# Hybrid DeltaNet and forgetting-attention layer: beta applied on the source side, the triangular inverse loaded in parts, z tiles last, attention keys loaded in blocks

**Profiler page.** The page is one execution under the profiler, slowest core; times in us unless marked ns, Lnnn a source line. Parts: engine busy times, 40 slices in busy tenths (PEclk is TensorE's granted clock), DMA queues, the critical chain, the costliest instruction groups (busy, mean ns, idle before and its releaser), DMA issues.

```text
span 782.0 us, 10726 instructions; the slowest of 8 cores (761.5 to 782.0 us)
## 1 busy us (share of the span) xinstructions
PE 702.5 (90%) x3842; PEld 587.4 (75%) x3842; DVE 487.7 (62%) x767; ACT 305.3 (39%) x730; POOL 131.7 (17%) x107
## 2 busy tenths in 40 slices
PE   5999899999999969699699999976699899899894
PEld 3888778888888858588588888745477788787783
DVE  5756477867777848414687997896244445346455
ACT  1024535746736737311223233244243444455440
POOL 0112102512413322230000000300000000223043
PEclk9999999999999989899899999998699899899998
DMA  8917531752871865976633424877345768956301
GB/s 210 293 33 162 142 109 40 165 162 79 181 184 51 157 147 98 177 185 210 150 107 108 134 68 142 193 188 216 124 122 167 171 146 268 269 149 194 109 0 54
DMA packets 91641, 114.64 MB, mean 147 GB/s; under 512 B 32036, under 2 KB 64036, under 8 KB 89508
## 3 DMA queue, kind: packets, MB, share of 16 engines
q1 hardware_dynamic: 91076, 110.29, 55.2%
q10 hardware_dynamic: 512, 3.67, 1.3%
HBM read 77.62 MB, written 36.31 MB: 146 GB/s over the span
## 4 chain that ended last, share of the span: by engine, by line
PE 25%; DVE 9%; DMA 8%; SPq 3%; issue 3%; POOL 1%; ACT 1%; POOLq 0%; DVEq 0%; ACTq 0%
PE bank L868 10%; PE bank L907 4%; DVE inv_tmp L1552 3%; DMA chain_vb<-dram_g_vb 3%; DVE inv_X L1556 3%; DMA att_K<-dram_k_lo 2%; DMA dram_g_XT<-inv_N 2%; PE bank L832 2%; PE bank L892 1%; PE bank L928 1%; PE bank L934 1%; PE bank L893 1%; SPq L616 1%; DMA dram_k_lo<-ring 1%; PE bank L941 1%
## 5 line engine op out<-in xcount | busy, mean ns | idle before, releaser
L868 PE MATMUL bank<-x_hi,w_hi 128*128 128x512 f32 (+2 forms) x608 | 232.7, 383 | 17.7 <-DVE w_lo L1563 8.2
L868 PE MATMUL bank<-x_hi,w_lo 128*128 128x512 f32 (+2 forms) x608 | 226.0, 372 | 0.0
L868 PE MATMUL bank<-x_lo,w_hi 128*128 128x512 f32 (+2 forms) x608 | 225.6, 371 | 0.0
L868 PEld LDWEIGHTS bank<-x_hi,w_hi 128*128 128x128 f32 x608 | 116.5, 192 | 37.2 <-DVE w_lo L1563 8.8
L868 PEld LDWEIGHTS bank<-x_hi,w_lo 128*128 128x128 f32 x608 | 116.2, 191 | 20.0
L868 PEld LDWEIGHTS bank<-x_lo,w_hi 128*128 128x128 f32 x608 | 116.6, 192 | 17.3
L1493 DVE SCALAR_TENSOR_TENSOR conv_acc<-conv_u,constants,conv_acc 128x512 f32<-128x512 f32 (+1 forms) x108 | 89.3, 827 | 24.7 <-ACT conv_acc L1196 22.1
L1358 ACT ACTIVATE att_p<-bank,constants 128x256 f32<-128x256 f32 (+1 forms) x128 | 59.0, 466 | 59.4 <-PE bank L893 50.1
L907 PE MATMUL bank<-att_p,att_v 128*128 128x256 f32 (+1 forms) x256 | 80.7, 399 | 0.0
L1552 DVE TENSOR_TENSOR inv_tmp<-inv_N,inv_X 128x63 f32<-128x63 f32 (+31 forms) x63 | 55.4, 880 | 2.6 <-DVE ring L1474 0.2
L1556 DVE TENSOR_TENSOR inv_X<-inv_X,inv_tmp 128x63 f32<-128x63 f32 (+31 forms) x63 | 55.6, 883 | 2.2
(11 more groups left out here) (177 smaller groups left out, 1067.1 us busy)
## 6 DMA issues: line engine op xcount, KB each, us to landing
w_raw<-in_w SPq DMA_DIRECT2D x31, 512.0 KB, 4.9
x_raw<-in_xT SPq DMA_DIRECT2D x14, 512.0 KB, 14.2
att_K<-dram_k_hi SPq DMA_DIRECT2D x10, 512.0 KB
dram_k_hi<-ring SPq DMA_DIRECT2D x16, 256.0 KB, 6.4
dram_k_lo<-ring SPq DMA_DIRECT2D x16, 256.0 KB, 6.5
dram_g_vb<-conv_vb SPq DMA_DIRECT2D x16, 256.0 KB, 4.7
conv_grow<-dram_gates SPq DMA_DIRECT2D x16, 256.0 KB, 6.7
conv_brow<-dram_gates SPq DMA_DIRECT2D x16, 256.0 KB, 7.2
```

The lines of the kernel that those rows point to most:

```text
L868: mm = pe.matmul(banks[bank_of(s)][:, 0:width_of(s)], w[t % 2][:, k * P:(k + 1) * P], x_cut(x, s, k), start=(k == 0 and n == 0), stop=(k = ...
```

**Timings so far.**

| quantity | value |
|---|---|
| median of 3 runs | 790.8 us (782.85 to 791.56) |
| the profiled execution | 783.82 us |
| its span, slowest core | 782.0 us (cores 761.5 to 782.0) |
| mean granted clock, that core | 0.957 |
| TensorE busy | 702.5 us, 90% of the span |
| VectorE, ScalarE, GpSimd busy | 487.7, 305.3, 131.7 us |
| DMA moved | 114.64 MB, mean 147 GB/s |

**Task.**

```python
qkv_a, z_a, beta_a, dec_a, q_b, k_b, v_b, z_b, f_b = split(x @ w_in)
# group A: gated delta rule
q, k, v = split(silu(causal_conv4(qkv_a)))
q = q * rsqrt(sum(q*q) + 1e-6) * 128**-0.5 ; k = k * rsqrt(sum(k*k) + 1e-6)
beta = sigmoid(beta_a) ; g = -exp(a_log) * softplus(dec_a + dt_bias) ; gc = cumsum(g in chunk)
lmat = strict_lower((k*beta) @ k.T * exp(gc_c - gc_s))
value, kcd = solve(I + lmat, [v*beta, k*beta*exp(gc)])
for each chunk:
    v_new = value - kcd @ S
    o = (q*exp(gc)) @ S + (q @ k.T * decay) @ v_new
    S = S * exp(g_last) + (k * exp(g_last - gc)).T @ v_new
y_a = rmsnorm(o) * gdn_norm_w * silu(z_a)
# group B: forgetting attention
y_b = softmax(q_b @ k_b.T / 8 + cum_q - cum_k, causal) @ v_b * silu(z_b)
out = layernorm(2**0.25 * x + concat(y_a, y_b) @ w_out)
```

**Change tried.** Beta multiplies the source position instead of the target: DT is scaled by the beta column of its own partition (gcol), vb no longer by beta, kend by beta as well, bexp no longer. The beta rows (conv_brow), a 256 KB broadcast load for each of 16 blocks, are gone, and their buffer (DTown) takes the product of the last block of a head, from which dt_dram is stored. The triangular matrix N is loaded in four parts, each in a slot of its own, and the inverse begins one slot sooner. Tiles zb 0 and fv 3 change places, so that the four zb tiles come last, and the maxima of head 0 and the transposes of v lie between the matmuls of these slots. Attention keys of heads 2 to 7 are loaded and copied in blocks of 512. The first x loads, the reload of the inverse, the own rows and the output weights have new places, the reciprocal is written to PSUM, and TensorE has a few matmuls ahead of the first product.

```diff
-            ("fv", 1), ("za", 0), ("za", 1), ("fv", 2), ("za", 2), ("za", 3), ("zb", 0), ("fv", 3), ("zb", 1), ("zb", 2), ("zb", 3)])
+            ("fv", 1), ("za", 0), ("za", 1), ("fv", 2), ("za", 2), ("za", 3), ("fv", 3), ("zb", 0), ("zb", 1), ("zb", 2), ("zb", 3)])
...
-INV_FIRST = INV_LOAD + 2
+INV_FIRST = INV_LOAD + 1
+N_PARTS = 4
...
-    return [place[min(TURN * (i + 1), INV_STEPS) - 1] + 1 for i in range(N_TURNS)]
+    last = [place[min(TURN * (i + 1), INV_STEPS) - 1] for i in range(N_TURNS)]
+    return [s + (2 if s >= END else 1) for s in last]
...
-            put(first + 7 + i * 3 // 4, ("max", h, i // NB, i % NB))
+            put(first + 4 + i * 5 // 4, ("max", h, i // NB, i % NB))
...
-EARLY_AT = {N_SLOTS - 2: [("max", 0, 0, i) for i in range(NB)], N_SLOTS - 1: [("max", 0, 1, i) for i in range(NB)],
-            N_SLOTS: [("v", 0, blk) for blk in range(NB)], N_SLOTS + 1: [("row", 0)]}
+EARLY_MAX = [("max", 0, a, i) for a in range(QCH) for i in range(NB)]
+EARLY_AT = {N_SLOTS - 3: EARLY_MAX[0:2], N_SLOTS - 2: EARLY_MAX[2:5], N_SLOTS - 1: EARLY_MAX[5:], N_SLOTS: [("v", 0, blk) for blk in range(NB)], N_SLOTS + 1: [("row", 0)]}
...
-OWN_LOAD, OUT_LOAD, OUT_SPLIT, OUT_STEP = 72, 76, 90, 5
+OWN_LOAD, OWN_MASK, OUT_LOAD = 44, 84, 50
+OUT_SPLIT_AT = (87, 91, 103, 107)
+INV_RELOAD = 21
...
+    def DT_beta(m):
+        return DTown if BLOCKS_M[m][1] == NB - 1 else DT[m % DTS]
...
                 for half, landed in enumerate((x_landed, x_more_landed)):
+                    if k < XS - 1:
+                        sp.wait_ge(x0_landed[2 * (k - 1) + half], 16)
...
             for b in range(NB):
+                if b > 1:
+                    sp.wait_ge(x0_landed[0], 16)
...
-            for k in range(1, XS - 1):
+            for k in range(1, XS):
                 load_x(k)
...
-            def load_brow(m):
-                h, b = BLOCKS_M[m]
-                if m >= 1:
-                    sp.wait_ge(DTb_ready, m)
-                sp.dma_start(brow, gates_dram[BETA + h:BETA + h + 1, b * BLOCK:(b + 1) * BLOCK].broadcast_to([P, BLOCK])
-                             .rearrange("p (i t) -> p i t", t=P)).then_inc(brow_landed, 16)
...
+            def load_keys_block(h, b):
+                i, cut = h % 2, slice(b * BLOCK, (b + 1) * BLOCK)
+                sp.wait_ge(scores_ready, NCH * (h - 2) + PER * (b + 1))
+                for dst, part in ((K1[i][0:FD, cut], "hi"), (K1[i][FD:, cut], "lo")):
+                    sp.dma_start(dst.bitcast(F32), paired[part][h][:, cut]).then_inc(keys_block[i][b], 16)
...
+                if INV_LOAD <= s < INV_LOAD + N_PARTS:
+                    if s == INV_LOAD:
+                        prepass_stored(sp)
+                    i = s - INV_LOAD
+                    rows = slice(i * HALF // N_PARTS, (i + 1) * HALF // N_PARTS)
+                    sp.dma_start(N3[:, rows, :], LD_dram.rearrange("f h c s t -> (f h c) s t")[:, rows, :]).then_inc(x_landed[i], 16)
...
-                        if b == NB - 1:
-                            sp.wait_ge(DT_ready, m + 1)
-                            sp.dma_start(dt_dram[:, h, :].rearrange("p (i t) -> p i t", t=P), DT[m % DTS][:, PER - QCH:, :])\
-                              .then_inc(dt_stored, 16)
                     if s == sk + 6:
                         store_block("kT", kT[m % 2], m, kT_ready, 2)
-                        if m + 1 < N_M:
-                            load_brow(m + 1)
+                        if b == NB - 1:
+                            sp.wait_ge(DTb_ready, m + 1)
+                            sp.dma_start(dt_dram[:, h, :].rearrange("p (i t) -> p i t", t=P), DT_beta(m)[:, PER - QCH:, :])\
+                              .then_inc(dt_stored, 16)
...
-                if un == NCH:
+                if un == INV_RELOAD:
                     sp.wait_ge(inv_stored, 32)
...
+            def keep_warm(n):
+                for i in range(n):
+                    pe.matmul(banks[7][:, 0:ROWS], ring[0][:, 0:P], ring[0][:, 0:ROWS], start=True, stop=True)
+            pe.wait_ge(kdec_arg, 1)
+            keep_warm(5)
...
                         pool.wait_ge(DT_ready, m + 1)
-                        pool.wait_ge(brow_landed, 16 * (m + 1))
-                        if b == NB - 1:
-                            pool.wait_ge(dt_stored, 16 * (h + 1))
-                        pool.tensor_tensor(DT[m % DTS], DT[m % DTS], brow, ALU.mult).then_inc(DTb_ready, 1)
+                        pool.wait_ge(cols_ready, 4)
+                        if b == NB - 1 and h > 0:
+                            pool.wait_ge(dt_stored, 16 * h)
+                        pool.tensor_tensor(DT_beta(m), DT[m % DTS], wide(gcol[:, PER * b:PER * (b + 1), h], P), ALU.mult).then_inc(DTb_ready, 1)
...
-                if un == NCH:
+                if un == CHAIN_FIRST - 4:
                     pool.wait_ge(inv_stored, 32)
                     pool.memset(S, 0.0).then_inc(chain_zeroed, 1)
...
-                if un == INV_STORE - 1:
+                if un == INV_STORE:
                     act.wait_ge(inv_steps, 2 * INV_STEPS)
...
-                        dve.tensor_tensor(vb[m % 2], four(B_VG), wide(gcol[:, cut, h], P), ALU.mult).then_inc(vb_ready, 1)
+                        dve.tensor_scalar(vb[m % 2], four(B_VG), 0.5, None, ALU.mult).then_inc(vb_ready, 1)
...
+                if j % (HALF // N_PARTS) == 0:
+                    i = j * N_PARTS // HALF
+                    dve.wait_ge(x_landed[i], N_BEFORE[i] + 16)
```

More of the change, by code:

```diff
@@ L305, in build @@
                 + [(n, BLOCK) for n in ("sq", "kn", "vb0", "vb1", "kend0", "kend1", "kT0", "kT1", "DT0", "DT1", "DT2", "DT3",
-                                        "grow0", "grow1", "acc", "brow")])
+                                        "grow0", "grow1", "acc", "DTown")])
     u = [pre[f"u{i}"] for i in range(3)]
@@ L312, in chunks @@
         return ap.rearrange("p (i t) -> p i t", t=P)
-    sq, kn, brow = chunks(pre["sq"]), chunks(pre["kn"]), chunks(pre["brow"])
+    sq, kn, DTown = chunks(pre["sq"]), chunks(pre["kn"]), chunks(pre["DTown"])
     vb, kend, kT, grow = ([chunks(pre[f"{n}{i}"]) for i in range(2)] for n in ("vb", "kend", "kT", "grow"))
@@ L348, in build @@
                + [("v0", NCH * 3 * FD), ("v1", NCH * 3 * FD)] + [(f"wo_raw{i}", D_MODEL) for i in range(WO - 1)]
-               + [(n, ROWS) for n in ("rec0", "rec1", "gate_rec0")], rounded)
+               + [("gate_rec0", ROWS)], rounded)
     K1, K2 = ([A1[f"{n}_{i}"] for i in range(2)] for n in ("K1", "K2"))
@@ L354, in build @@
     v_feat = A1["v_feat"]
-    rec, gt = [A2["rec0"], A2["rec1"]], [A2["gate_rec0"], A1["gate_rec1"]]
+    gt = [A2["gate_rec0"], A1["gate_rec1"]]
     Y = place("y", RING_BASE, KT * ROWS).rearrange("p (k t) -> p k t", t=ROWS)
@@ L420, in build @@
         "gap_ready DT_ready DTb_ready g_done LT_ready sqq_ready ssq_done qe_ready")
[L421 removed]
+    grow_landed = sems("grow_landed", 2)
     stored = {"vb": sems("stored_vb", 2), "kend": sems("stored_kend", 2), "kT": sems("stored_kT", 2), "LT": sems("stored_LT", DTS)}
     q_stored, dt_stored = sem("q_stored"), sem("dt_stored")
[L424 to L425 removed]
+    X_set, inv_steps, XT_turned, inv_stored = named("X_set inv_steps XT_turned inv_stored")
     z_tanh = sem("z_tanh")
@@ L443, in build, with keys_landed @@
         "out_done summed ln_steps var_ready rstd_ready centered res_out out_stored")
+    keys_block = [stored["vb"] + stored["kend"], stored["kT"] + stored["LT"][0:2]]
+    keys_before = [[16 * N_M // 2] * 4, [16 * N_M // 2] * 2 + [48 * N_M // DTS] * 2]
+    KEYS_OF_BLOCK = 32
+    def keys_landed(eng, h, b):
+        eng.wait_ge(keys_block[h % 2][b], keys_before[h % 2][b] + KEYS_OF_BLOCK * (h // 2))
     x_more_landed = [kend_landed[0], kend_landed[1], chunk_landed[0], chunk_landed[1]]
@@ L449, in build @@
     W_MORE = 16
+    def DT_beta(m):
+        return DTown if BLOCKS_M[m][1] == NB - 1 else DT[m % DTS]
+    N_BEFORE = X_MORE
     def x_done(k, half=1):
@@ L590, in load_queries, with load_keys, load_cum @@
                     sp.dma_start(dst.bitcast(F32), q_paired[part][h]).then_inc(Q_landed[i], 16)
-            def load_keys(h, parts=(0, 1)):
+            def load_keys(h):
                 i = h % 2
[L594 to L604, removed]
+                sp.wait_ge(rows_set, 3 * h + 1)
+                for dst, src in ((K2[i][0:FD], paired["hi"][h]), (K2[i][FD + 1:FD + 2], neg_cum_dram[h:h + 1]),
+                                 (K1[i][0:FD], paired["hi"][h]), (K1[i][FD:], paired["lo"][h])):
+                    sp.dma_start(dst.bitcast(F32), src).then_inc(K_landed[i], 16)
+            def load_keys_block(h, b):
[3 more added lines that the diff above has]
+                    sp.dma_start(dst.bitcast(F32), paired[part][h][:, cut]).then_inc(keys_block[i][b], 16)
+            def load_cum(h):
+                sp.wait_ge(scores_ready, NCH * (h - 1))
+                sp.dma_start(K2[h % 2][FD + 1:FD + 2].bitcast(F32), neg_cum_dram[h:h + 1]).then_inc(K_landed[h % 2], 16)
```

(76 more changed lines are left out.)

12 lines of the change are left out of this document (2 added, 10 removed).

**Estimate beforehand.** The projection was taken as bound by TensorE, which stands still waiting for helpers, GpSimd being late through beta row loads. Gains of 19 us less about 2 us given back made 17 us: 774 us, range 760 to 786.

**Effect.** The edit saved 2.9% of the run time.

| | before | after |
|---|---|---|
| median of 4 runs each | 791.18 us (782.85 to 794.61) | 765.83 us (763.89 to 767.96) |
| ratio of the runs, 95% interval | | 0.9714 (0.9632 to 0.9796) |
| profiled execution, its span | 783.82 us, 782.0 us | 763.89 us, 762.1 us |
| spans of the eight cores | 761.5 to 782.0 us | 735.2 to 762.1 us |
| TensorE busy, slowest core | 702.5 us | 704.6 us |

The kernel is faster: the ratio takes 22.6 us off 791.18 us. TensorE does the same work, so the time came out of its idle stretches and of the stretches at a lower clock. In some runs one die shows a lower clock and takes longer; the ratios and the means leave such runs out, the medians keep them.

The account below looks back on a forecast made before the run.

Parts of the forecast that it names:

- The projection: Projection, 260 to 340 us: without GpSimd's waits for beta rows, 11 us of idle time and 2 us of clock gained.
- From the end of the projection to the chain: After the projection: inverse begins one slot earlier, maxima lie between z matmuls; 4 of the 6.9 us inverse wait gained.
- Keys in blocks: Attention keys loaded in blocks should remove half of TensorE's 4.4 us wait for att_K, 2 us.
- the late places: New load places and moved output splits: 0 us; for the loads, more SyncE queue waits against earlier first pieces.
- The start: Start of the kernel: put at 0 us.
- Given back: About 2 us lost again, since the ring's stores and the inverse's own loads still share the queue.
- The way to the other side: Inverse's four loads, later store and reload delay the chain, costing more than projection gains: 800 us; over 1% slower, 0.04.

Follow-up runs that it names:

- the second measurement: The kernel after, without an edit, measured again on another chip in the series of the follow-up runs: ratio to before 0.9612 (0.9557 to 0.9666).

**Why the prediction was right, and where its sum was off.**

The forecast was 774 us with a range of 760 to 786; the kernel took 765.83 us, a gain of 22.6 us by the ratio (0.9714, interval 0.9632 to 0.9796) where 17 us were forecast. The main cause of the outcome, and the one part whose effect stands clear both in the time and in the trace, is the one that was named: beta taken from a column on chip in place of a row that comes by a broadcast DMA. This part put alone into the kernel before gave 0.984 (0.9765 to 0.9916), 12.6 us, and cut the stretch of the projection where it acts, from a quarter to six tenths of its matmuls, from 179.3 to 167.6 us; the full change cut it to 167.8 us. It is about half of the outcome. The other half came after the projection, where the forecast had less, and is shown only in part.

- **The projection, forecast 13 us (11 idle, 2 clock).** Measured 11.5 us in that stretch, median of the cores, of which 8.7 us are idle time that went from 10.6 to 1.9 us; the other 2.8 us are time in which TensorE was busy, and go with the clock, which was 0.91 before in 80 us of the slowest core and is 1.00 now. The mechanism was right: in the kernel before, TensorE waited there in all eight cores for the low parts of the weights (w_lo) and the norms of the keys, both behind GpSimd's waits for the beta rows, 29.0 us between 255 and 400 us. With the row loads and this wait put into the kernel after, the stretch took 179.8 us, and TensorE had the same two waits. One thing was not foreseen. With the row loads put back but no wait, the stretch took 173.6 us, in five of eight cores with another stall of 3.7 to 7.1 us: SyncE issued the stores of a ring buffer late, and TensorE lacked a bank. So the wait alone, taken away with the loads left, would have given 6.2 us; it is the loads being gone as well that gives the rest. Whether their place in SyncE's queue or their 4 MB does it was not separated.
- **From the end of the projection to the chain, forecast 4 us of the wait for the inverse read back.** Measured 2.7 us between the last projection matmul and the first scores, and 1.6 us from there to the first step of the chain, 4.3 us; the second measurement of the same kernel had 0.7 us in place of the 1.6. The sum came out by luck. The larger part lies where the maxima moved out, to between the z matmuls: this stretch took 5.6 us in all six executions with them moved, and 8.3 and 8.4 us in the two without. There is no wait for the inverse in it. That wait did shrink, from 6.9 to 2.8 us in the slowest cores and from 4.7 to 2.2 us in the median core, but the stretch that holds it gained little, as a new wait for the cumulative row of a head came up in front of it, 0.8 to 3.4 us in all eight cores.
- **Keys in blocks 2 us, the late places 0. This is the step of the prediction that missed.** The stretch of the chain fell by 6.7 us in the profiled execution, and by 5.0 us in the one of the second measurement. With whole keys and the old late places put back into the kernel after, the kernel took 0.9781 of before where the kernel after took 0.9612 in the same series, 13 us, and 0.9714 in the first, 5 us. I had read one line, TensorE's wait of 4.4 us for the key copy, and took the rest of the places as neutral. That line did vanish (0.5 us), but with whole keys in the new kernel it would have been 9.8 to 14.1 us and not 4.4. Left out too were the waits for the chunk loads: TensorE waited 2.2 and 5.7 us for a chunk's vb in cores 2 and 3 before, and not at all after, though 4.3 us remain in core 0. The 5 to 13 us are for keys, maxima, own rows, output weights and reload together; with the keys and maxima alone put back the kernel took 0.9748 of before, which is too near either side to say what each is worth.
- **The start, forecast 0.** Nothing clear of noise. The first pass and the next quarter of the projection took 171.2 us where they took 169.1, but the same start took 169.1 to 171.6 us in other executions.
- **Given back, forecast 2 us.** The last four tenths of the projection took 148.3 us in both kernels. With beta on the source side alone they took 151.9 us, so 3.6 us were given back there, and the rest of the change made up for it. The reason given, transfers that share the queue, was not tested.
- **The way to the other side, 800 us,** was that the later store and reload of the inverse push the chain back. The chain's first step came 1.6 us sooner behind the first scores, not later.

What stays open: the parts don't add. With the row loads and the wait put back into the kernel after, its projection is 12 us longer, yet the whole kernel was at 0.9748 of before, 3 us above one measurement of the kernel after and 11 us above the other, and the chain's stretch was shorter, 150.7 us where the kernel after had 156.1 and 157.8 us. Seen from that side, the beta part is worth 3 to 11 us in the whole kernel, and 12.6 us when it is put into the kernel before. Nor were the late places split into the own rows, the output weights and the reload. I can't say from these runs why the chain ran faster when the cores reached it later, nor why whole keys cost more than they did before.

**What to carry to other kernels.**

A helper engine that waits for a DMA costs what stands behind it in its order, not what its own product is worth: here 16 multiplications of 1.3 us each waited 43.7 us in all for their rows, and TensorE stood still for the low part of a weight tile and a norm that had nothing to do with them. Look first whether the operand is already on chip in another layout, and whether the algebra lets you use it there: scaling the source position made a row broadcast into a column that was there. And a load that nobody waits for is not free: with the wait gone and the loads left, half of the gain in that stretch was missing.

Places of transfers and the size of a load can be worth more than the one stall seen in the profile: a wait of 4.4 us stood for 5 to 13 us. Such changes are judged by repeated runs and by all cores, since one profile moved by 2 us in the same stretch and the kernel's time by 0.01 in the ratio. And a wait is read over the whole span: with whole keys in the new kernel, TensorE waited 2.9 us for their copy in a window from 550 to 760 us, and 11.6 us in all.

**What the runs showed of the hardware.**

- The clock was lower where TensorE had stood idle: from 260 to 340 us the slowest core was granted 0.91 with 12.6 us idle before, and 1.00, the level of 2.4 GHz throughout, with 0.6 us idle after. It did 351 matmuls in these 80 us before and 426 after.
- Matmuls on zeros ahead of the first product made the first products faster in most cores. Before, the first product took 0.76 to 0.80 us in all eight cores, with TensorE idle for 5.74 us ahead of it in core 0. After, with ten small matmuls on zeros ahead, it took 0.50 or 0.51 us in five cores and 0.78 to 0.80 us in the other three, one of them the slowest core (core 5). Products of 0.41 us or less began at 13.2 to 18.0 us before and at 6.8 to 15.4 us after. Core 0 before, and then core 0 after:

```profile
5.74 0.79 PE L855 MATMUL bank<-x_hi,w_hi 128*128 128x512 f32 x1 [5.74 <-ACT w_hi L1155]
6.33 0.63 PE L855 MATMUL bank<-x_lo,w_hi 128*128 128x512 f32 x1
...
6.32 0.50 PE L883 MATMUL bank<-x_hi,w_hi 128*128 128x512 f32 x1 [0.38 <-ACT w_hi L1185]
6.68 0.50 PE L883 MATMUL bank<-x_lo,w_hi 128*128 128x512 f32 x1
```

  The gain did not last: in core 0 after, products from 12.8 to 15.4 us took 0.63 us again, at a granted clock of 0.66 and 0.50 (12 to 14 and 14 to 16 us), and the first pass as a whole was no shorter. The column of the granted clock reads 1.00 up to 16 us in core 0 before, while products took 0.63 us until 15.0 us and 0.39 us from 16.3 us; so at the start the durations tell more than that column.
- The row loads, one row of 2 KB read into 128 partitions, 256 KB, landed 3.6 to 9.3 us after their issue, 7.2 us in the middle (kernel before, core 0).
